# Between two sub-layers: first feature tile from ready-made parts, tile 1 ahead of tile 0, the last square added last

### Which function is being tuned?

```python
def rms_norm(x, g):
    xf = x.astype(jnp.float32)
    y = xf * lax.rsqrt(jnp.mean(xf * xf, axis=-1, keepdims=True) + RMS_EPS)
    return (y * g.astype(jnp.float32)).astype(x.dtype)

def swiglu(x, w_gate, w_up, w_down):
    return (jax.nn.silu(x @ w_gate) * (x @ w_up)) @ w_down
...
        f = swiglu(rms_norm(h, g[0]), ffn_w_gate[i, 0], ffn_w_up[i, 0], ffn_w_down[i, 0])
        h = h + 0.5 * rms_norm(f, g[1])
        m = rms_norm(h, g[2])
...
        h = h + rms_norm(m, g[3])
        f = swiglu(rms_norm(h, g[4]), ffn_w_gate[i, 1], ffn_w_up[i, 1], ffn_w_down[i, 1])
        h = h + 0.5 * rms_norm(f, g[5])
```

### What was edited?

The squares of tiles 4 and 5 are made one by one. The ones-matmul takes tile 6, the accumulated tile 0, then tile 7. While the norm factor is being made, VectorE forms `x0 = xT[0] * pre_gain` and `f0 = fT[0] * (post_gain * pre_gain)`. After the factor it forms `f0 * post_f`, then `y_hi[0]` as `f0 + x0`, the same sum once more in float32, and `y_lo[0]`. Then come the residual updates, tile 1 before tile 0.

```diff
+            nc.vector.tensor_tensor(gg[:], gains[:, KT:KT + 80:16], gains[:, 2 * KT:2 * KT + 80:16],
+                                    ALU.mult).then_inc(gg_ready, 1)
...
-                        a.wait_ge(x_ready, KT * (b - 1) + d + 1)
+                        a.wait_ge(x_ready, KT * (b - 1) + (1 if d == 1 else d + 1))
...
-                for n in range(3):
+                for n in range(2):
                     a.wait_ge(f_done, KT * k + 2 * n + 2)
                     b0 = bank_out(t)[2 * n]
                     nc.scalar.activation(sq[:, 2 * n:2 * n + 2, t0:L], ps[:, b0:b0 + 2, t0:L], ACT.Square)\
                         .then_inc(f_sq, 1)
-                    if n < 2:
-                        save_f(n)
-                for d in range(6, 8):
+                    save_f(n)
+                for d in range(4, 8):
                     a.wait_ge(f_done, KT * k + d + 1)
                     nc.scalar.activation(sq[:, d, t0:L], ps[:, bank_out(t)[d], t0:L], ACT.Square).then_inc(f_sq, 1)
...
+                order = list(range(KT))
+                if t.u < 5:
+                    b = t.u + 1
+                    order[0:2] = [1, 0]
+                    tn = SUBS[b].t_in
+
+                    v.wait_ge(f_saved, 3 * k + 1)
+                    nc.vector.tensor_scalar(x0, xT[:, 0, :], gains[:, SUBS[b].pre:SUBS[b].pre + 1], None, ALU.mult)
+                    v.wait_ge(gg_ready, 1)
+                    nc.vector.tensor_scalar(f0[:, t0:L], fT[:, 0, t0:L], gg[:, t.u:t.u + 1], None,
+                                            ALU.mult).then_inc(part_ready, 1)
+                    v.wait_ge(part_ready, b)
+                    v.wait_ge(post_ready, k + 1)
+                    nc.vector.tensor_tensor(f0[:, t0:L], f0[:, t0:L], post_f[:, t0:L], ALU.mult).then_inc(first_t, 1)
+                    v.wait_ge(first_t, b)
+                    nc.vector.tensor_tensor(y_hi[:, 0, tn:L], f0[:, tn:L], x0[:, tn:L], ALU.add).then_inc(yh_ready, 1)
+                    nc.vector.tensor_tensor(f0[:, tn:L], f0[:, tn:L], x0[:, tn:L], ALU.add).then_inc(first_y, 1)
+                    v.wait_ge(first_y, b)
+                    v.wait_ge(yh_ready, KT * b + 1)
+                    nc.vector.tensor_tensor(y_lo[:, 0, tn:L], f0[:, tn:L], y_hi[:, 0, tn:L].bitcast(F32),
+                                            ALU.subtract).then_inc(yl_ready, 1)
...
                 u_of(0)
-                for d in range(KT):
-                    if d > 0:
-                        u_of(d + 1)
...
+                for i in range(KT):
+                    d = order[i]
+                    if i > 0:
+                        u_of(i + 1)
...
-                    if d == 0:
-                        if t.u < 5:
-                            b = t.u + 1
-                            v.wait_ge(x_ready, KT * (b - 1) + 1)
-                            nc.vector.tensor_scalar(y_hi[:, 0, SUBS[b].t_in:L], xT[:, 0, SUBS[b].t_in:L],
-                                                    gains[:, SUBS[b].pre:SUBS[b].pre + 1], None,
-                                                    ALU.mult).then_inc(yh_ready, 1)
+                    if i == 0:
                         u_of(1)
-                    elif t.u < 5:
-                        y_low(t.u + 1, d - 1)
+                    elif t.u < 5 and i != 2:
+                        y_low(t.u + 1, max(i - 1, 1))
...
-                    for d in (6, 7, 0):
+                    for d in (6, 0, 7):
...
                         mm = nc.tensor.matmul(ps[:, bank_post(t), t0:L], cst("ones"), sq[:, d, t0:L],
-                                              start=(d == 6), stop=(d == 0))
+                                              start=(d == 6), stop=(d == 7))
```

More of the change, by code:

```diff
@@ L160, in build @@
         sinks = sb("sinks", [P, NH])
+        gg = sb("gg", [P, 5])
         rms_inv = sb("rms_inv", [P, L])
@@ L203, in build @@
         scaled = sq[:, 2:4, :]
+        x0, f0 = sq[:, 4, :], sq[:, 5, :]
         e = sq[:].rearrange("p a b -> p (a b)")[:, 0:4 * SB_W].rearrange("p (r a n) -> p r a n", r=2, a=2)
@@ L239, in build @@
         x_ready = sem("x_ready")
+        gg_ready = sem("gg_ready")
+        part_ready = sem("part_ready")
+        first_t = sem("first_t")
+        first_y = sem("first_y")
         yh_ready = sem("yh_ready")
@@ L853, in _ @@
                 k, t0 = t.u, t.t_out
-                v.wait_ge(f_sq, 5 * k + 2)
+                v.wait_ge(f_sq, 6 * k + 2)
                 nc.vector.tensor_tensor(sq[:, 0:2, t0:L], sq[:, 0:2, t0:L], sq[:, 2:4, t0:L],
@@ L866, in _ @@
                 v.wait_ge(f_acc, 4 * k + 2)
-                v.wait_ge(f_sq, 5 * k + 3)
+                v.wait_ge(f_sq, 6 * k + 4)
                 nc.vector.tensor_tensor(sq[:, 0:2, t0:L], sq[:, 0:2, t0:L], sq[:, 4:6, t0:L],
@@ L873, in _ @@
                 for d in range(6, 8):
-                    v.wait_ge(f_sq, 5 * k + d - 2)
+                    v.wait_ge(f_sq, 6 * k + d - 1)
                     nc.vector.tensor_copy(fT[:, d, t0:L], ps[:, bank_out(t)[d], t0:L]).then_inc(f_saved2, 1)
+                order = list(range(KT))
[18 more added lines that the diff above has]
+                                            ALU.subtract).then_inc(yl_ready, 1)
                 v.wait_ge(post_ready, k + 1)
@@ L879, in _, with u_of @@
                 v.wait_ge(f_saved2, 2 * k + 2)
[L881 to L886, removed]
+                def u_of(i):
+                    if i < KT:
+                        if i >= 2:
+                            v.wait_ge(x_ready, KT * k + i - 1)
+                        nc.vector.tensor_tensor(scaled[:, i % 2, t0:L], fT[:, order[i], t0:L], post_f[:, t0:L],
                                                 ALU.mult).then_inc(u_ready, 1)
                 u_of(0)
-                for d in range(KT):
-                    if d > 0:
-                        u_of(d + 1)
-                    v.wait_ge(u_ready, KT * k + d + 1)
-                    nc.vector.scalar_tensor_tensor(out=xT[:, d, t0:L], in0=scaled[:, d % 2, t0:L],
+                for i in range(KT):
+                    d = order[i]
+                    if i > 0:
+                        u_of(i + 1)
+                    v.wait_ge(u_ready, KT * k + i + 1)
+                    nc.vector.scalar_tensor_tensor(out=xT[:, d, t0:L], in0=scaled[:, i % 2, t0:L],
                                                    scalar=gains[:, t.post + d:t.post + d + 1],
@@ L1235, in post_sums @@
                         else:
-                            pe.wait_ge(f_sq, 5 * t.u + d - 2)
+                            pe.wait_ge(f_sq, 6 * t.u + d - 1)
                         mm = nc.tensor.matmul(ps[:, bank_post(t), t0:L], cst("ones"), sq[:, d, t0:L],
-                                              start=(d == 6), stop=(d == 0))
+                                              start=(d == 6), stop=(d == 7))
                         if d == 6:
```

### What does the profiler show before the change?

The page is one execution under the profiler, slowest core; times in us unless marked ns, Lnnn a source line. Parts: engine busy times, 40 slices in busy tenths (PEclk is TensorE's granted clock), DMA queues, the critical chain, the costliest instruction groups (busy, mean ns, idle before and its releaser), DMA issues.

```text
span 1112.3 us, 20339 instructions
## 1 busy us (share of the span) xinstructions
PE 1056.5 (95%) x8276; PEld 1029.9 (93%) x8276; DVE 639.3 (57%) x844; ACT 504.8 (45%) x690; POOL 11.2 (1%) x19
## 2 busy tenths in 40 slices
PE   5999999998989999999999999999997999999996
PEld 5999999897888899999998999999896789999996
DVE  5565544565555567565437755544677667755543
ACT  5554433453444455344335543443543746544431
POOL 0000000000000000000000000000011000000000
PEclk9999999998999999999999999999998999999998
DMA  7464544423232336445452654454341053755531
GB/s 268 179 224 162 189 160 181 151 76 114 83 108 85 144 112 230 162 178 180 165 185 76 227 189 167 173 188 158 108 152 39 1 189 117 253 197 181 182 130 38
DMA packets 24820, 169.61 MB, mean 152 GB/s; under 512 B 3008, under 2 KB 4032, under 8 KB 4672
## 3 DMA queue, kind: packets, MB, share of 16 engines
q1 hardware_dynamic: 24336, 167.85, 42.8%
q10 hardware_dynamic: 432, 1.00, 0.2%
HBM read 167.79 MB, written 1.05 MB: 152 GB/s over the span
## 4 chain that ended last, share of the span: by engine, by line
PE 89%; DVE 6%; ACT 3%; issue 1%; DMA 1%; SPq 0%; DVEq 0%
PE ps L918 25%; PE ps L919 25%; PE ps L920 24%; PE ps L943 3%; PE ps L945 3%; PE ps L952 3%; DVE w_lo L586 1%; PE ps L1169 1%; PE ps L1067 1%; PE ps L1238 1%; PE ps L1086 1%; PE ps L1155 1%; DMA raw<-in_panels_dram 1%; ACT w_hi L390 1%; DVE z L714 1%
## 5 line engine op out<-in xcount | busy, mean ns | idle before, releaser
L586 DVE TENSOR_TENSOR w_lo<-raw,w_hi 128x1024 fp32r<-128x1024 f32 x316 | 376.0, 1229 | 252.8 <-ACT w_hi L390 252.5
L390 ACT CAST w_hi<-raw 128x1024 fp32r<-128x1024 f32 x316 | 316.5, 1047 | 410.9 <-PE ps L920 339.0
L918 PE MATMUL ps<-y_hi,w_lo 128*128 128x272 f32 (+1 forms) x1536 | 444.8, 290 | 1.8 <-DVE y_lo L826 1.0
L920 PE MATMUL ps<-y_lo,w_hi 128*128 128x272 f32 (+1 forms) x1536 | 441.9, 288 | 0.0
L919 PE MATMUL ps<-y_hi,w_hi 128*128 128x272 f32 (+1 forms) x1536 | 440.3, 287 | 0.0
L918 PEld LDWEIGHTS ps<-y_hi,w_lo 128*128 128x128 f32 x1536 | 290.1, 189 | 3.8 <-issue 2.9
L919 PEld LDWEIGHTS ps<-y_hi,w_hi 128*128 128x128 f32 x1536 | 290.0, 189 | 0.3
L920 PEld LDWEIGHTS ps<-y_lo,w_hi 128*128 128x128 f32 x1536 | 290.1, 189 | 0.0
L919 PE MATMUL ps<-h_hi,w_hi 128*128 (+2 forms) x704 | 201.8, 287 | 0.0
L920 PE MATMUL ps<-h_lo,w_hi 128*128 (+2 forms) x704 | 201.0, 286 | 0.0
L918 PE MATMUL ps<-h_hi,w_lo 128*128 (+2 forms) x704 | 200.8, 285 | 0.0
(11 more groups left out here) (104 smaller groups left out, 747.1 us busy)
## 6 DMA issues: line engine op xcount, KB each, us to landing
raw<-in_panels_dram SPq DMA_DIRECT2D x157, 1024.0 KB, 4.8
xT<-in_x_dram SPq DMA_DIRECT2D x2, 544.0 KB, 8.3
raw<-in_panels_dram SPq DMA_DIRECT2D x2, 512.0 KB, 6.2
out_dram<-xT SPq DMA_DIRECT2D x8, 128.0 KB, 1.9
const<-in_const_dram ACTq DMA_DIRECT2D x1, 920.0 KB, 8.3
gains<-in_gains_dram ACTq DMA_DIRECT2D x1, 48.0 KB, 4.1
sinks<-in_sinks_dram ACTq DMA_DIRECT2D x1, 8.0 KB, 9.2
```

Source lines behind the costliest of these rows:

```text
L390: nc.scalar.copy(w_hi[:, g % SLOTS, part], raw[:, g % RAW_SLOTS, part]).then_inc(hi_ready, 1)
L586: nc.vector.tensor_tensor(w_lo[:, g % SLOTS, part], raw[:, g % RAW_SLOTS, part], w_hi[:, g % SLOTS, part].bitcast(F32), ALU.subtract).then ...
L918: nc.tensor.matmul(dst, w_lo[:, slot, pc], yh, start=first, stop=False)
L920: return nc.tensor.matmul(dst, w_hi[:, slot, pc], yl, start=False, stop=last)
```

### What were the times without the change?

| what | value |
|---|---|
| median time | 1113.21 us |
| profiled execution, its own time | 1114.23 us |
| its span | 1112.3 us |
| TensorE matmul busy | 1056.5 us (95%) |
| VectorE busy | 639.3 us (57%) |
| ScalarE busy | 504.8 us (45%) |
| mean granted TensorE clock | 0.982 |
| TensorE at the first input tile, idle until VectorE's `y_hi` | 11.7 us in 5 times |

### What was expected?

TensorE (95% busy) was taken as the bound, idle about 2.4 us per boundary behind a serial chain. About 2.1 us from the boundaries and end plus 1.2 us of clock made 3.3 us: 1109.9 us, range 1107.6 to 1112.2.

### Did it help?

Change in run time: -0.37%.

The changed kernel took 1109.03 us (median of 9 runs, 1107.72 to 1112.08), the kernel before 1113.21 us (9 runs, 1111.97 to 1117.02). The ratio is 0.9963 with a 95% interval of 0.9948 to 0.9977: 2.6 to 5.8 us faster, 4.2 us between the medians. The two profiled executions lie only 2.0 us apart (spans 1112.3 and 1110.3 us), for that of the changed kernel was the slowest of its nine runs.

What follows compares the result with a forecast made beforehand.

Steps and rivals of the forecast that it cites:

- the chain: Five boundaries and the end: shorter serial work from last square to y_hi lets TensorE start sooner, about 2.1 us in all.
- one clock fall fewer: Behind the boundaries: a shorter TensorE idle stretch spares one of three falls to clock 0.50, about 1.2 us.
- One of three VectorE steps between the norm factor and the first tile taken out: From factor to y_hi at each boundary: a product and a sum replace three steps, TensorE starts about 0.45 us sooner.
- The sum of squares with tile 7 last: Ones-matmul at boundaries: one pass instead of two behind tile 7, about 0.2 us gained; behind stick-breaking attention about 0.5 lost.
- Tiles 1 and 2 late: After y_hi[0]: tile 1's high part about 2.4 us behind tile 0's; with tile 2 some 0.3 us lost at full-clock boundaries.

### Why was the prediction right in its time, and where a step of it failed?

The prediction was 1109.9 us (1107.6 to 1112.2), faster by 3.3 us: 2.1 us from the chain and 1.2 us from one clock fall fewer. The kernel took 1109.03 us. The main cause of the gain is that TensorE gets its first input tile sooner: at four of five boundaries 0.53 to 0.58 us sooner behind the last projection matmul, 2.2 us over the five, and 0.13 us at the end. With TensorE kept busy through the idle stretch in both kernels, so that their profiles show no clock fall there, the changed kernel was still faster, by 3.5 us by medians, 2.5 by means and 1.4 by the ratios to the kernel before. The forecast total came true in part by luck, as its second term is not borne out.

- One of three VectorE steps between the norm factor and the first tile taken out, put at 0.45 us: right. With the first tile from ready-made parts and the old sum, all five boundaries were 0.37 to 0.40 us shorter. The missing 0.07 us is that in the changed kernel the product starts 0.10 us behind the factor's end instead of 0.03.
- The sum of squares with tile 7 last, put at 0.2 us gained, and 0.5 us lost behind stick-breaking attention: right. That part alone gave 0.14 to 0.19 us at four boundaries, lost 0.57 us at the other, and by itself left the time unchanged (ratio 1.0008, 0.9989 to 1.0028). In the full kernel that boundary came out 0.06 us longer, where nothing gained was forecast.
- Tiles 1 and 2 late, put at 0.3 us lost where the clock is full: wrong in size, next to nothing was lost. Behind the first boundary tile 1's high part was ready at 220.99, 2.22 us behind TensorE's start and not 2.4, so TensorE found it in time; by tile 3 the lag was 0.02 us. VectorE's steps can follow each other faster than their durations add up (behind that boundary two sums began at 218.28 and 218.64, 0.36 us apart at 0.44 each).
- One clock fall fewer, 1.2 us: this is the step that failed, as far as the record shows. The falls do come from the idle stretch, for with filler matmuls in it none was left behind a boundary in the profiles, and the kernel before then took 1107.71 us instead of 1112.80. One fall cost 1.3 to 1.5 us, a little more than the 1.2 us put down for it. But nothing shows that an idle stretch of 1.97 us instead of 2.36 spares one: the clock fell behind three of five boundaries in the profiles of both kernels. With the parts alone (1.97 us idle) it fell behind four, with the sum alone (2.36 us idle) behind one. The mean granted clock was 0.9834 both over 48 runs of the kernel before and over the 9 of the changed one, where one fall fewer in each run would be 0.0015 more (3.4 us at half clock in 1112), two to three times what the average of nine runs is uncertain by. This mean counts the falls inside the two attention stages too, which vary more, so a spared fall is made unlikely and not ruled out.
- Not foreseen: the new tensor of 20 bytes moves what lies behind it, and the down-projections take 0.30 us more in the long stages and 0.30 less in the short one. The moved placement alone, in the kernel before, reproduced both. The Trainium skill, in "SBUF — State Buffer", under "Door 1: The DMA port swizzle", speaks of 16-byte lines in SBUF and a penalty for each crossing to a new one. By that figure, as an estimate, a row that began on a line and is moved by 20 bytes lies across one line more. But the stage of 256 tokens got faster by the move, so the measurements here do not follow that rule by itself.

What stays open: chain (-2.34) and placement (+0.6) come to about 1.7 us, below the measured 2.6 to 5.8. The two halves of the change timed apart do not add up to it either: with the first tile from ready-made parts alone the kernel was 1.4 us faster by its ratio, with the new order of the sum alone 0.9 us slower, neither clear of no difference. The profiled pair doesn't hold the rest, for it lies only 2.0 us apart: boundaries and end -2.34, the stick-breaking stage -3.75 (158.70 us from first tile to last matmul instead of 162.45), the other stages +4.1. Of the 3.75 us, 1.25 are the clock fall behind the first boundary that the changed kernel's execution did not have, and 2.5 had arisen by 49 us into the stage, from 28 us on, where the clock falls inside it lay at other moments. Two kernels with identical instructions, their tensors 20 bytes apart, differed there by 2.2 us in the same way. Of the 4.1 us, 3.0 are two clock falls behind boundaries that the kernel before's execution did not have. So what goes beyond some 1.7 us is of the size by which the stages vary with the moments of their clock falls; that the change moves them for the better isn't shown.

### What carries over to other kernels?

Where one engine waits for a chain of small steps on another, take out of it every step whose inputs are there early: a factor times gain plus residual can be two steps behind the factor instead of three. Look at each such boundary by itself, since moving the last addend helped where tile 7 was last and cost as much where the accumulated tile was. If idle stretches of about 2 us are followed by half clock, a few matmuls that write a free bank can be worth more than shortening the stretch by 0.4 us: 5.1 us here by medians, against 2.3 that the shorter chain saved. They do not keep the clock up in every run: three of 12 runs of one filled kernel took 1114 us at a granted clock of 0.981. Judge a gain of a few microseconds by the traced lengths of what was changed, since the total also carries falls of the clock in other stages.

### What did the runs show of the hardware?

- Idle stretches of TensorE of 1.97 us and of 2.36 us were each followed, behind some boundaries and not behind others of the same execution, by 3.4 us at a granted clock of 0.50: 11 times in 20 over four profiles. With filler matmuls and 0.5 to 0.6 us of idle time none was, in 20 over four profiles. A fall cost 1.3 to 1.5 us.
- Twenty bytes more in front of a tensor changed a stretch of TensorE-bound work by 0.30 us in 193 (the down-projection in it 65.95 to 66.24 us), with no wait to be seen: up for 272 columns, down for 256. Moving by 64 bytes changed the same stretches by -0.16 and +0.58 us.
- The same instructions of the stick-breaking stage took 151.1 or 153.3 us, in one profile each. All of the difference arose between 29 and 75 us into the stage, where the clock falls lay at different moments. The windowed stage took 111.3 us with 6.8 us at half clock and 116.4 us with 20.5 us, alike for the first 44 us.
